# Weaving the first attention scores into the turning of keys and values, and moving one conditioning product

## The chip, the cores and the metric

The kernel runs on one core of a Trainium2 chip. The metric is the device time of one execution in microseconds (us). Six instruction streams run side by side and meet at semaphores: TensorE (PE in the rows; PEld is its weight load), VectorE (DVE), ScalarE (ACT), GpSimd (POOL) and SyncE (SP, which issues all DMAs here). Each stream is executed in the order in which it is written.

## The reference

One layer of a decoder on a prompt of 1024 tokens and on 8 sample rows that have caches of 2048 positions. With `mod` = silu(c) @ w_ada + b_ada, nine vectors per row:

```python
h = x * (1 + mod[:, 1]) + mod[:, 0]
x = layer_norm(ALPHA * x + 0.5 * mod[:, 2] * swiglu(h, ffn1...))
h = x * (1 + mod[:, 4]) + mod[:, 3]
out, k_a, v_a, k_b, v_b = mixer(h)            # attention, w_in and w_out
x = layer_norm(ALPHA * x + mod[:, 5] * out)
h = x * (1 + mod[:, 7]) + mod[:, 6]
x = layer_norm(ALPHA * x + 0.5 * mod[:, 8] * swiglu(h, ffn2...))
```

The mixer has 8 heads "A" (three dilated windows, merged by their softmax denominators) and 8 query heads "B" (window of 128, 2 key and value heads, learned sinks), both with a relative bias. It returns, besides the output, the keys and values of the prompt and of the samples, which are outputs of the kernel too. All is float32.

## The kernel before, in words

Activations lie transposed in SBUF: 8 tiles of 128 features by 1032 columns (1024 prompt tokens and 8 samples), in three groups of 344 columns. A float32 product is three matmuls of rounded halves: Hhi with Whi, Hlo with Whi, Hhi with Wlo (`mm3`, L211 to L213). The weights come as RAW tiles by DMA; ScalarE makes Whi (L309), GpSimd Wlo (L313), and `W[...].ready` then frees the RAW slot for the next fetch.

**First feed-forward part.** It has 11 chunks of two hidden tiles. A chunk is six units (hidden tile j, column group g), each 48 matmuls into a pair of psum banks (`up_pe`, L345); the pairs alternate, so a unit waits until the unit two before it has been read: ScalarE makes SIL from one bank (L400), VectorE the product GF (L436). Then come 24 short products for the way down. For the later thirds of the conditioning (`mod` 2 to 8) the product silu(c) @ w_ada is cut into halves of 24 matmuls (`ada_pe`, L539, rows of L546) that are put between the units. The first chunk alone holds two such halves: `ffn_pe` (L371) runs the first when `i == 3`, ahead of the fourth unit, and the second behind the sixth. Their operands are ADA tiles of 1 MB, three to a half, in three buffers: SyncE fetches the first half when the layer's input is complete (L1622, L1623), the second when the first half's last matmuls have read the buffers (`ada_fetch`, L532), and then the next chunk's RAW tiles (L305). ScalarE's order in a chunk is SIL and Ghi of each unit in turn; behind the third unit stand two splits of the next chunk's weights (`refill_after`, L408), which wait for those RAW tiles.

**From the projection to the attention.** Eighteen projection tiles land in projT. TensorE then turns the samples' rows (L1418; VectorE copies them into RS, step "rows2", L1474) and the keys and values of 8 blocks of 128 tokens (`kv_pe`, L1228): ten transposes a block, five for keys into two banks, five for values into two more. Even blocks use banks 0 to 3, odd ones banks 4 to 7. ScalarE copies the keys to KST (`kv_act`, four buffers, freed by the stores), VectorE the values to VT (`kv_dve`). SyncE stores each block when both have been copied (`kv_sp`, L1254).

The attention of the prompt runs over 40 units (8 of kind B, 32 of kind A). Unit u has one or two score steps (`scores_pe`, banks 0 to 3), VectorE adds the bias and finds the row maxima (`scores_dve`, L1013), ScalarE takes the exponential (`exp_act`, L1039), VectorE the reciprocals (`recip_dve`), GpSimd scales (`norm_unit_pool`, L1071), TensorE turns the result (`turn_pe`, L1086, banks 4 and 5) and multiplies it with the values. Before the loop over the units stand the scores of units 0 and 1 (four steps); the loop at unit u makes the scores of unit u + 2. The first score step on VectorE waits for the bias table BIASB and the sinks (`bb_in`).

**The samples' part.** VectorE makes the scores of the samples' own new keys (`samp_new_dve`, L1478) after the four steps. At the end of unit 0 in the loop `samp_max_dve` (L1492) adds the samples' bias table and these scores; it waits for `samp_tables` and for `new_in` (L1500). The new scores change their layout through DRAM: `samp_new_sp` (L1353) stores SNEWT to new_rows, waits, and loads SV from it. SyncE's order there is:

```python
table_b_sp(sp)
samp_outs_sp(sp)
for b in range(TB):
    kv_sp(sp, b)
for n in range(3):
    samp_values_sp(sp, n)
samp_tables_sp(sp)
samp_new_sp(sp)
table_a_sp(sp)
```

`samp_values_sp` issues four loads each (SK), `samp_tables_sp` six (who, the sinks, SBIAS).

Of the kernel before, what the change touches and what calls it, by code (L numbers as in the profile page):

```python
# [9 lines left out]
P = 128  # L10
# [5 lines left out]
TB = TP // P  # L16
# [6 lines left out]
HD = 64  # L23
NH = 8
PT = 18
TQA, TQB, TKA, TKB, TVA, TVB = 0, 4, 8, 12, 13, 17
# [88 lines left out]
def build(nc, io):  # L115

    ctx = ExitStack()
    with ctx:
        arena = Arena(nc)

        def sem(name):
            return ctx.enter_context(nc.semaphore(name))
# [248 lines left out]
        def ffn_pe(pe, x, r, ub, db, units, ada=(), norm=None, down0=0, fresh=False,  # L371
                   late_norm=None):

            for i, (j, g) in enumerate(units):
                if i == 3 and len(ada) == 2:
                    ada_pe(pe, *ada[0])
                if g == 0:
                    pe.wait_ge(x.w.ready, 6 * r + 3 + 2 * (j + 1))
                up_pe(pe, x, r, ub + i, j, g, i, fresh)
                if i == 0 and late_norm is not None:  # L380
                    var_pe(pe, late_norm, NG - 1)
            if ada:
                ada_pe(pe, *ada[-1])
            pe.wait_ge(x.w.ready, 6 * r + 3 + 6)
            for g in range(len(units) // 2):
                if norm is not None and g == 2:
                    mean_pe(pe, norm, 0)
                pe.wait_ge(x.g_ready, ub + units.index((1, g)) + 3)
                for d in range(KT):
                    v = KT * g + d  # L390
                    if norm is not None and v == 2 * KT + 2:
                        mean_pe(pe, norm, 1)
                    down_pe(pe, x, db + v, d, g, bank[4 + (down0 + v) % 3])
                    if v == 2 and ada and ada[-1][2]:
                        ada_turn_pe(pe, ada[-1][0])
# [570 lines left out]
        def scores_pe(pe, u, st):  # L966
            if u >= UNITS or st >= steps(u):
                return
            m, i = STEP_AT[u] + st, u % TB
            r = m % 2  # L970
            if m >= 2:
                pe.wait_ge(s_read, 2 * (m - 1))
            queries = slice(i * P, (i + 1) * P)
            if is_b(u):
                n = (min(i, 1) + 1) * P
                for t in (2 * st, 2 * st + 1):
                    for e in range(2):
                        h = slice(HD * e, HD * e + HD)
                        last = pe.matmul(bank[2 * e + r][:, (t % 2) * 2 * P:(t % 2) * 2 * P + n],
                                         projT[h, TQB + t, queries], projT[h, TKB, (i + 1) * P - n:(i + 1) * P],  # L980
                                         start=True, stop=True)
            else:
                t, first = u // TB - 1, 512 * st
                n = min(512, (i + 1) * P - first)
                for e in range(2):
                    h = slice(HD * e, HD * e + HD)
                    last = pe.matmul(bank[2 * e + r][:, 0:n], projT[h, TQA + t, queries],  # L987
                                     projT[h, TKA + t, first:first + n], start=True, stop=True)
            last.then_inc(s_done, 1)
# [60 lines left out]
        def recip_dve(dve, u):  # L1050
            if u >= UNITS:
                return
            dve.wait_ge(exp_done, 2 * u + 2)
            n = NH if is_b(u) else 2
            if is_b(u):
                dve.wait_ge(sink_exp, u + 1)
                dve.tensor_tensor(U_DEN[:, u % 3, :], U_DEN[:, u % 3, :], U_SINK[:, u % 3, :], ALU.add).then_inc(den_sum, 1)
                dve.wait_ge(den_sum, u + 1)
            dve.reciprocal(U_RDEN[:, u % 3, 0:n], U_DEN[:, u % 3, 0:n]).then_inc(rden_done, 1)  # L1059
# [116 lines left out]
        def attention_pe(pe):  # L1176
            for u in range(2):
                for st in range(2):
                    scores_pe(pe, u, st)
            for u in range(UNITS):  # L1180
                for half in range(2):
                    scores_pe(pe, u + 2, half)
                    turn_pe(pe, u, half)
                    if u == 7 and half == 0:
                        samp_out_pe(pe)
                values_pe(pe, u - 1)
                if u == 2:
                    samp_rows_turn_pe(pe)
                if 3 <= u < 6:
                    samp_values_pe(pe, range(3 * u - 9, min(3 * u - 6, NS)))  # L1190
            values_pe(pe, UNITS - 1)

        def attention_dve(dve):
            for u in range(2):
                for st in range(2):
                    scores_dve(dve, u, st)
            samp_new_dve(dve)
            recip_dve(dve, 0)
            for u in range(UNITS):
                scores_dve(dve, u + 2, 0)  # L1200
                turn_evac(dve, u, 0)
                scores_dve(dve, u + 2, 1)
                recip_dve(dve, u + 1)
                turn_evac(dve, u, 1)
                outs_dve(dve, u - 1)
                if u in SAMPLE_STEPS:
                    SAMPLE_STEPS[u](dve)
            outs_dve(dve, UNITS - 1)

        def attention_act(act):  # L1210
            for u in range(2):
                for e in range(2):
                    exp_act(act, u, e)
            for u in range(UNITS):
                for half in range(2):
                    turn_evac(act, u, half)
                for e in range(2):
                    exp_act(act, u + 2, e)
                outs_act(act, u - 1)
                if u == 0:  # L1220
                    samp_act_run(act)
# [3 lines left out]
                norm_unit_pool(pool, u)  # L1225


        def kv_pe(pe, b):  # L1228

            if b == 1:  # L1230
                pe.wait_ge(samp_dve, samp_at["rows2"])
            if b >= 2:
                pe.wait_ge(k_evac, b - 1)
                pe.wait_ge(v_evac, b - 1)
            for which, tiles in enumerate((list(range(TKA, TKA + 4)) + [TKB], list(range(TVA, TVA + 4)) + [TVB])):
                for n, t in enumerate(tiles):
                    last = pe.transpose(bank[4 * (b % 2) + 2 * which + n // 4][:, (n % 4) * P:(n % 4 + 1) * P],
                                        projT[:, t, b * P:(b + 1) * P], ident[:, :])
            last.then_inc(kv_turned, 1)

        def kv_act(act, b):
            act.wait_ge(kv_turned, b + 1)
            if b >= 4:
                act.wait_ge(k_stored[b % 4], 16)
            act.activation(KST[b % 4][:, 0:512], bank[4 * (b % 2)], ACT.Copy)
            act.activation(KST[b % 4][:, 512:640], bank[4 * (b % 2) + 1][:, 0:P], ACT.Copy).then_inc(k_evac, 1)

        def kv_dve(dve, b):
            dve.wait_ge(kv_turned, b + 1)
            low, high = bank[4 * (b % 2) + 2], bank[4 * (b % 2) + 3]  # L1250
            dve.tensor_copy(VT[:, b, 0:NH, 0:HD], low.rearrange("p (h a) -> p h a", a=HD))
            dve.tensor_copy(VT[:, b, NH:, 0:HD], high[:, 0:P].rearrange("p (h a) -> p h a", a=HD)).then_inc(v_evac, 1)

        def kv_sp(sp, b):  # L1254

# [208 lines left out]
        def samp_keys_dve(dve):  # L1464
            dve.wait_ge(samp_pe, 1)
            for k in range(2):
                last = dve.tensor_copy(RS[:, k * 512:(k + 1) * 512], bank[6 + k][0:NS, :])
            samp_step(dve, "rows1", last)
            for n in range(NS):
                samp_sum_dve(dve, n)  # L1470
            dve.wait_ge(samp_pe, 2)
            for k in range(2):
                dve.tensor_copy(RS[:, (2 + k) * 512:(3 + k) * 512], bank[6 + k][0:NS, :])
            samp_step(dve, "rows2", dve.tensor_copy(RS[:, 4 * 512:], bank[5][0:NS, 0:2 * P]))  # L1474
            for b in range(TB):
                kv_dve(dve, b)

        def samp_new_dve(dve):  # L1478
            def step(name, ins):
# [259 lines left out]
        def _(act):  # L1739
# [49 lines left out]
            for t in range(6, PT):  # L1789
                tile_act(act, t // 2, t % 2, t + 2 < PT)  # L1790
                if 9 <= t < 9 + NS:
                    spread_act(act, t - 9)
            for b in range(TB):
                kv_act(act, b)
            attention_act(act)
            for q in range(2):
                split_hi(act, "wout", WOUT_SLOT[q], q % 2, q // 2)
# [152 lines left out]
        def _(pe):  # L1950
# [58 lines left out]
                    spread_pe(pe, t - 9)  # L2009
            pe.wait_ge(q_copied, NS)  # L2010
            samp_rows_pe(pe, range(8, PT))
            for b in range(TB):
                kv_pe(pe, b)
            pe.wait_ge(k_evac, TB)
            pe.wait_ge(v_evac, TB)
            samp_scores_pe(pe)
            attention_pe(pe)
            for d in range(KT):
                tile_pe(pe, "wout", wout_done, wout_evac, d // 2, d % 2, WOUT_SLOT[d], mix_split if d == 0 else None)
# [56 lines left out]
```

## Time and profile before

| | |
|---|---|
| time, median of 3 runs | 2267.2 us (2265.6 to 2269.57) |
| profiled execution's own time | 2266.84 us |
| its span | 2265.1 us |
| TensorE busy | 2161.6 us, 95% of the span |
| TensorE weight loads | 1976.8 us, 87% |
| VectorE / ScalarE / GpSimd busy | 778.9 / 580.7 / 614.4 us |
| mean granted TensorE clock | 0.986 |

Busy shares are averages over the whole span. The chain of waits tells which work ended last at each moment; where an engine's row names a releaser in brackets, the engine stood idle for that long before the row, and the releaser ended the wait. A row that merges several instructions gives the start of the first and the length from there to the end of the last.

### The profile page before, as it was taken

What the parts mean: (1) busy time and instruction counts of PE and PEld (TensorE: products, weight loads), DVE (VectorE), ACT (ScalarE), POOL (GpSimd) and SP (SyncE); (2) the same over time, 40 slices, a digit from 0 to 9 for tenths busy, and PEclk for the clock granted to TensorE, in tenths of its full rate; (3) what the DMA queues carried; (4) which work ended last, traced back from release to release, by engine and by line L of the source; (5) the groups of instructions that cost most, each with busy time, mean ns of one, the idle gap of its engine ahead of it and who ended that gap; (6) DMA issues with size and microseconds to landing.
All of it is one profiled execution on the core that took longest, in us unless ns stands there. A gap on an engine that the chain in (4) does not pass through costs nothing.

```text
span 2265.1 us, 33136 instructions
## 1 busy us (share of the span) xinstructions
PE 2161.6 (95%) x13244; PEld 1976.8 (87%) x13244; DVE 778.9 (34%) x1709; ACT 580.7 (26%) x1071; POOL 614.4 (27%) x397
## 2 busy tenths in 40 slices
PE   6799999999999998999979989999999999999997
PEld 2689999999999997998844449899999999999995
DVE  1532122321223229202365652751222211222327
ACT  2311111112111123422265561361111111111114
POOL 1232322223222230124233333132323232323210
PEclk8899999999999999999989999999999999999999
DMA  8372222321321110413242012111111111111002
GB/s 288 131 231 94 84 66 93 112 93 38 112 93 38 47 38 19 148 47 108 101 169 106 1 38 66 38 47 48 56 37 56 37 56 37 56 37 56 28 1 75
DMA packets 168942, 171.36 MB, mean 76 GB/s; under 512 B 14370, under 2 KB 130834, under 8 KB 168324
## 3 DMA queue, kind: packets, MB, share of 16 engines
q1 hardware_dynamic: 168836, 169.84, 23.2%
q8 instruction: 80, 1.31, 0.2%
q14 instruction: 26, 0.21, 0.0%
HBM read 156.91 MB, written 19.20 MB: 78 GB/s over the span
## 4 chain that ended last, share of the span: by engine, by line
PE 87%; DVE 6%; ACT 2%; issue 2%; SPq 2%; DMA 1%; POOL 0%; DVEq 0%; ACTq 0%
PE psum L211 26%; PE psum L213 25%; PE psum L212 25%; PE psum L1086 2%; PE psum L546 2%; PE psum L1145 1%; PE psum L987 1%; DVE NT L694 1%; PE psum L1443 1%; DMA ADA<-in_w_ada 1%; SPq L499 1%; PE psum L644 1%; DVE Y L659 1%; DVE Y L679 1%; PE psum L1136 1%
## 5 line engine op out<-in xcount | busy, mean ns | idle before, releaser
L211 PE MATMUL psum<-Hhi,Whi 128*128 128x344 f32 x2736 | 878.7, 321 | 19.5 <-DVE Hlo L703 10.3
L213 PE MATMUL psum<-Hhi,Wlo 128*128 128x344 f32 x2736 | 875.2, 320 | 0.0
L212 PE MATMUL psum<-Hlo,Whi 128*128 128x344 f32 x2736 | 874.4, 320 | 0.0
L313 POOL TENSOR_TENSOR Wlo<-RAW,Whi 128x1024 fp32r<-128x1024 f32 x158 | 383.2, 2446 | 696.9 <-ACT Whi L309 696.3
L211 PEld LDWEIGHTS psum<-Hhi,Whi 128*128 128x128 f32 x2736 | 515.9, 189 | 29.9 <-issue 23.0
L213 PEld LDWEIGHTS psum<-Hhi,Wlo 128*128 128x128 f32 x2736 | 515.6, 188 | 0.0
L212 PEld LDWEIGHTS psum<-Hlo,Whi 128*128 128x128 f32 x2736 | 514.9, 188 | 0.3
L436 DVE TENSOR_TENSOR GF<-SIL,psum 128x344 f32<-128x344 f32 x132 | 67.6, 512 | 902.7 <-ACT SIL L400 900.1
L443 DVE SCALAR_TENSOR_TENSOR Y<-psum,G,Y 128x344 f32<-128x344 f32 (+1 forms) x528 | 301.2, 573 | 180.5 <-PE psum L213 180.5
L211 PE MATMUL psum<-Ghi,Whi 128*128 128x344 f32 x1056 | 340.2, 322 | 2.4 <-DVE Y L443 2.4
L212 PE MATMUL psum<-Glo,Whi 128*128 128x344 f32 x1056 | 338.0, 320 | 0.0
L213 PE MATMUL psum<-Ghi,Wlo 128*128 128x344 f32 x1056 | 337.2, 319 | 0.0
L477 POOL TENSOR_TENSOR Glo<-GF,Ghi 128x344 fp32r<-128x344 f32 x132 | 126.1, 956 | 719.9 <-ACT Ghi L406 719.9
L309 ACT ACTIVATE Whi<-RAW 128x1024 fp32r<-128x1024 f32 x158 | 159.4, 1048 | 524.1 <-PE psum L213 455.3
L400 ACT ACTIVATE SIL<-psum 128x344 f32<-128x344 f32 x132 | 60.3, 457 | 683.6 <-PE psum L213 683.6
L211 PEld LDWEIGHTS psum<-Ghi,Whi 128*128 128x128 f32 x1056 | 198.0, 187 | 11.2 <-issue 7.5
L213 PEld LDWEIGHTS psum<-Ghi,Wlo 128*128 128x128 f32 x1056 | 198.8, 188 | 0.0
L212 PEld LDWEIGHTS psum<-Glo,Whi 128*128 128x128 f32 x1056 | 198.3, 188 | 0.4
L1086 PEld LDWEIGHTS psum<-ident,SLOT 128*128 128x128 f32 x408 | 45.7, 146 | 62.3 <-POOL SLOT L1074 30.5
L1086 PE MATMUL psum<-ident,SLOT 128*128 128x128 f32 x408 | 64.3, 293 | 26.6 <-POOL SLOT L1074 10.7
L406 ACT ACTIVATE Ghi<-GF 128x344 fp32r<-128x344 f32 x132 | 65.0, 493 | 86.9 <-DVE GF L436 86.9
L1074 POOL TENSOR_SCALAR SLOT<-SLOT,U_RDEN 128x128 f32<-128x128 f32 (+7 forms) x64 | 46.9, 745 | 81.8 <-DVE U_RDEN L1059 81.8
(192 smaller groups left out, 1312.0 us busy)
## 6 DMA issues: line engine op xcount, KB each, us to landing
ADA<-in_w_ada SPq DMA_DIRECT2D x38, 1024.0 KB, 9.6
RAW<-in_ffn_wg SPq DMA_DIRECT2D x44, 512.0 KB, 3.8
RAW<-in_ffn_wu SPq DMA_DIRECT2D x44, 512.0 KB, 3.7
RAW<-in_ffn_wd SPq DMA_DIRECT2D x44, 512.0 KB, 3.7
RAW<-in_w_in SPq DMA_DIRECT2D x36, 256.0 KB, 3.2
SK<-in_cache_a_k SPq DMA_DIRECT2D x24, 256.0 KB, 3.5
SK<-in_cache_a_v SPq DMA_DIRECT2D x24, 256.0 KB, 3.7
joint_rows<-joint_heads SPq DMA_DIRECT2D x1, 4608.0 KB, 27.7
```

Source lines behind the costliest of these rows:

```text
L211: pe.matmul(out, whi, xhi, start=first, stop=False)
L212: pe.matmul(out, whi, xlo, start=False, stop=False)
L213: return pe.matmul(out, wlo, xhi, start=False, stop=last)
L309: act.activation(Whi[slot][:, :, :], RAW[raw][:, :, :], ACT.Copy).then_inc(W[phase].hi, 1)
L313: pool.tensor_tensor(Wlo[slot][:, :, :], RAW[raw][:, :, :], Whi[slot][:, :, :].bitcast(F32), ALU.subtract).then_inc(W[phase].ready, 1)
L400: act.activation(SIL[i % 2][:, :], bank[2 * (i % 2)][:, 0:TG], ACT.Silu).then_inc(x.silu_done, 1)
L406: act.activation(Ghi[j][:, group(g)], GF[i % 2][:, :], ACT.Copy).then_inc(x.g_hi, 1)
L436: dve.tensor_tensor(GF[i % 2][:, :], SIL[i % 2][:, :], bank[2 * (i % 2) + 1][:, 0:TG], ALU.mult).then_inc(x.gf_done, 1)
L443: last = dve.scalar_tensor_tensor(Y[:, d, cols], bk[:, 0:n], G9[:, d, 0:1], Y[:, d, cols], ALU.mult, ALU.add)
L477: pool.tensor_tensor(Glo[j][:, group(g)], GF[i % 2][:, :], Ghi[j][:, group(g)].bitcast(F32), ALU.subtract).then_inc(x.g_ready, 1)
L1074: pool.tensor_scalar(s, s, U_RDEN[:, u % 3, e:e + 1], 1.0, ALU.mult, ALU.mult).then_inc(normed, 1)
L1086: last = pe.transpose(bank[4 + p % 2][:, j * P:(j + 1) * P], slot(u, e)[:, c:c + P], ident[:, :])
```

## The change

Two edits. In `ffn_pe` the first of the first chunk's two conditioning halves stands before the fifth unit instead of the fourth. And the turning of keys and values moves from between projection and attention into the attention's head: on every engine, the score steps of units 0 and 1 alternate with four blocks each. Keys now use banks 4 and 5 and values banks 6 and 7 in every block, with a semaphore of their own for turned keys; a block's keys are turned when the keys of the block before have been copied, and likewise its values. The first block, not the second, waits for "rows2". The samples' old scores are turned after the last block as before; the reciprocals of unit 0 stand between VectorE's copies of blocks 5 and 6. SyncE's and GpSimd's programs are the same text.

```diff
             for i, (j, g) in enumerate(units):
-                if i == 3 and len(ada) == 2:
+                if i == 4 and len(ada) == 2:
                     ada_pe(pe, *ada[0])
...
         def attention_pe(pe):
             for u in range(2):
                 for st in range(2):
                     scores_pe(pe, u, st)
+                for b in range(4 * u, 4 * u + 4):
+                    kv_pe(pe, b)
+            pe.wait_ge(k_evac, TB)
+            pe.wait_ge(v_evac, TB)
+            samp_scores_pe(pe)
             for u in range(UNITS):
...
         def attention_dve(dve):
                 for st in range(2):
                     scores_dve(dve, u, st)
+                for b in range(4 * u, 4 * u + 4):
+                    if b == 6:
+                        recip_dve(dve, 0)
+                    kv_dve(dve, b)
             samp_new_dve(dve)
-            recip_dve(dve, 0)
             for u in range(UNITS):
...
         def attention_act(act):
             for u in range(2):
                 for e in range(2):
+                    for b in (4 * u + 2 * e, 4 * u + 2 * e + 1):
+                        kv_act(act, b)
                     exp_act(act, u, e)
...
         def kv_pe(pe, b):
-            if b == 1:
+            if b == 0:
                 pe.wait_ge(samp_dve, samp_at["rows2"])
-            if b >= 2:
-                pe.wait_ge(k_evac, b - 1)
-                pe.wait_ge(v_evac, b - 1)
-            for which, tiles in enumerate((list(range(TKA, TKA + 4)) + [TKB], list(range(TVA, TVA + 4)) + [TVB])):
-                for n, t in enumerate(tiles):
-                    last = pe.transpose(bank[4 * (b % 2) + 2 * which + n // 4][:, (n % 4) * P:(n % 4 + 1) * P],
-                                        projT[:, t, b * P:(b + 1) * P], ident[:, :])
+            else:
+                pe.wait_ge(k_evac, b)
+            for n, t in enumerate(list(range(TKA, TKA + 4)) + [TKB]):
+                last = pe.transpose(bank[4 + n // 4][:, (n % 4) * P:(n % 4 + 1) * P], projT[:, t, b * P:(b + 1) * P], ident[:, :])
+            last.then_inc(k_turned, 1)
+            if b:
+                pe.wait_ge(v_evac, b)
+            for n, t in enumerate(list(range(TVA, TVA + 4)) + [TVB]):
+                last = pe.transpose(bank[6 + n // 4][:, (n % 4) * P:(n % 4 + 1) * P], projT[:, t, b * P:(b + 1) * P], ident[:, :])
             last.then_inc(kv_turned, 1)
...
```

`kv_act` waits for `k_turned` and reads banks 4 and 5, `kv_dve` reads banks 6 and 7; the old loops over `kv_pe`, `kv_act` and `kv_dve` and the old place of `samp_scores_pe` are taken out.

## Rows read from the trace of the kernel before

**Rows 1.** The page: chain that ended last, shares of the span by engine.
```profile
PE 87%; DVE 6%; ACT 2%; issue 2%; SPq 2%; DMA 1%; POOL 0%; DVEq 0%; ACTq 0%
```
**Rows 2.** TensorE's timeline, 77 to 125 us: start, length, engine, line, work, [idle before, releaser].
```profile
77.00 0.39 PE L211 MATMUL psum<-Hhi,Whi 128*128 128x344 f32 x1 [2.94 <-DVE Hlo L703]
...
84.47 0.32 PE L213 MATMUL psum<-Hhi,Wlo 128*128 128x344 f32 x1
93.45 6.56 PE L546 MATMUL psum<-ADA,siluT 128*32 128x512 f32 x24 [8.66 <-DMA ADA<-in_w_ada]
...
116.31 0.42 PE L211 MATMUL psum<-Hhi,Whi 128*128 128x344 f32 x1 [1.03 <-DVE GF L436]
...
124.05 3.63 PE L546 MATMUL psum<-ADA,siluT 128*32 128x512 f32 x24
```
**Rows 3.** Stretches: window, length, busy of the five engines, granted clock, DMA share, GB/s.
```profile
75.00:85.00 10.00, 7.79 (x48) 7.53 (x48) 8.05 (x18) 7.45 (x13) 1.99 (x1) 1.00 0.12 33
...
93.40:96.00 2.60, 2.55 (x10) 0.67 (x13) 0.00 (x0) 0.00 (x0) 0.00 (x0) 0.50 0.00 0
```
**Rows 4.** SyncE's timeline, 82 to 103 us (the first row spans both halves' issues).
```profile
82.55 18.94 SPq L536 DMA_DIRECT2D ADA<-in_w_ada  x6
101.54 0.73 SPq L305 DMA_DIRECT2D RAW<-in_ffn_wg  x1
```
**Rows 5.** ScalarE's timeline, 112 to 116 us.
```profile
112.50 1.06 ACT L309 ACTIVATE Whi<-RAW 128x1024 fp32r<-128x1024 f32 x1 [24.63 <-DMA RAW<-in_ffn_wg]
...
115.28 0.44 ACT L400 ACTIVATE SIL<-psum 128x344 f32<-128x344 f32 x1
```
**Rows 6.** VectorE's timeline, 1120 to 1150 us.
```profile
1120.65 0.28 DVE L1252 COPY VT<-psum 128x128 f32<-128x128 f32 x1
...
1122.40 0.69 DVE L1251 COPY VT<-psum 128x512 f32<-128x512 f32 x1 [0.38 <-PE psum L1237]
...
1128.09 0.28 DVE L1252 COPY VT<-psum 128x128 f32<-128x128 f32 x1
1129.94 0.17 DVE L1002 TENSOR_SCALAR nsink<-sinkb 128x8 f32<-128x8 f32 x1 [1.57 <-PE psum L979]
...
1132.56 0.48 DVE L1013 CUSTOM_DVE_ANT_0 SLOT<-psum,BIASB,nsink 128x256 f32<-128x256 f32 x1
...
1136.00 0.67 DVE L1484 TENSOR_TENSOR NEW<-RS 8x512 f32<-8x512 f32 x1
...
1138.62 0.17 DVE L1057 TENSOR_TENSOR U_DEN<-U_DEN,U_SINK 128x8 f32<-128x8 f32 x1
...
1146.78 0.80 DVE L1501 TENSOR_TENSOR SR<-SBIAS,SV 64x3 f32<-64x3 f32 x1
```
**Rows 7.** SyncE's timeline: three loads in a quiet stretch, then 1120 to 1145 us.
```profile
1018.82 1.29 SPq L1322 DMA_DIRECT2D SK<-in_cache_a_k  x3
...
1120.10 0.36 SPq L1258 DMA_DIRECT2D out_ak_prompt<-KST  x1
...
1129.19 0.59 SPq L1258 DMA_DIRECT2D out_ak_prompt<-KST  x1
...
1131.88 1.39 SPq L1322 DMA_DIRECT2D SK<-in_cache_a_v  x3
...
1142.02 0.48 SPq L1356 DMA_DIRECT2D new_rows<-SNEWT  x1
1143.84 1.15 SPq L1359 DMA_DIRECT2D SV<-new_rows  x2
```
**Rows 8.** The tile SV, 1110 to 1160 us: its loads from issue to landing.
```profile
DMA to landing us min/median/max: 2.2/2.2/2.3
```
**Rows 9.** DMA issues, 1115 to 1116.2 us: line, count, KB each, us to landing.
```profile
sinkb<-in_sinks SPq DMA_DIRECT2D x1, 4.0 KB, 5.2
```
**Rows 10.** TensorE's timeline, 1116 to 1134 us.
```profile
1116.83 1.25 PE L1237 MATMUL psum<-ident,projT 128*128 128x128 f32 x10
...
1131.38 2.22 PE L979 MATMUL psum<-projT 64*128 64x256 f32 x16 [1.03 <-DVE U_NEG L1013]
```

More of the change, by code:

```diff
@@ L1225, in attention_pool @@
                 norm_unit_pool(pool, u)
+        k_turned = sem("k_turned")
         def kv_pe(pe, b):
-            if b == 1:
+            if b == 0:
                 pe.wait_ge(samp_dve, samp_at["rows2"])
-            if b >= 2:
-                pe.wait_ge(k_evac, b - 1)
-                pe.wait_ge(v_evac, b - 1)
-            for which, tiles in enumerate((list(range(TKA, TKA + 4)) + [TKB], list(range(TVA, TVA + 4)) + [TVB])):
-                for n, t in enumerate(tiles):
-                    last = pe.transpose(bank[4 * (b % 2) + 2 * which + n // 4][:, (n % 4) * P:(n % 4 + 1) * P],
-                                        projT[:, t, b * P:(b + 1) * P], ident[:, :])
+            else:
[7 more added lines that the diff above has]
+                last = pe.transpose(bank[6 + n // 4][:, (n % 4) * P:(n % 4 + 1) * P], projT[:, t, b * P:(b + 1) * P], ident[:, :])
@@ L1239, in kv_pe @@
             last.then_inc(kv_turned, 1)
         def kv_act(act, b):
-            act.wait_ge(kv_turned, b + 1)
+            act.wait_ge(k_turned, b + 1)
             if b >= 4:
                 act.wait_ge(k_stored[b % 4], 16)
-            act.activation(KST[b % 4][:, 0:512], bank[4 * (b % 2)], ACT.Copy)
-            act.activation(KST[b % 4][:, 512:640], bank[4 * (b % 2) + 1][:, 0:P], ACT.Copy).then_inc(k_evac, 1)
+            act.activation(KST[b % 4][:, 0:512], bank[4], ACT.Copy)
+            act.activation(KST[b % 4][:, 512:640], bank[5][:, 0:P], ACT.Copy).then_inc(k_evac, 1)
@@ L1248, in kv_dve @@
         def kv_dve(dve, b):
             dve.wait_ge(kv_turned, b + 1)
-            low, high = bank[4 * (b % 2) + 2], bank[4 * (b % 2) + 3]
-            dve.tensor_copy(VT[:, b, 0:NH, 0:HD], low.rearrange("p (h a) -> p h a", a=HD))
-            dve.tensor_copy(VT[:, b, NH:, 0:HD], high[:, 0:P].rearrange("p (h a) -> p h a", a=HD)).then_inc(v_evac, 1)
+            dve.tensor_copy(VT[:, b, 0:NH, 0:HD], bank[6].rearrange("p (h a) -> p h a", a=HD))
+            dve.tensor_copy(VT[:, b, NH:, 0:HD], bank[7][:, 0:P].rearrange("p (h a) -> p h a", a=HD)).then_inc(v_evac, 1)
@@ L1474, in samp_keys_dve @@
             samp_step(dve, "rows2", dve.tensor_copy(RS[:, 4 * 512:], bank[5][0:NS, 0:2 * P]))
-            for b in range(TB):
-                kv_dve(dve, b)
         def samp_new_dve(dve):
@@ L1792, in _ @@
                     spread_act(act, t - 9)
-            for b in range(TB):
-                kv_act(act, b)
             attention_act(act)
@@ L2011, in _ @@
             samp_rows_pe(pe, range(8, PT))
[L2012 to L2016, printed above, removed]
             attention_pe(pe)
```

## The prediction

> **What bounds the kernel now.** I read the chain of waits first. Its shares [rows 1] put 87% of the span on TensorE, so a change elsewhere pays only where TensorE stands still and something else is the chain. The change touches two such places. For each I read TensorE's timeline for the gap, then the timelines of the engines that end it.
>
> *The conditioning half (84 to 124 us).* TensorE finishes its third unit of the first chunk at about 84.8, stands 8.66 us for the ADA load, and then needs 6.56 us for 24 matmuls [rows 2]. The same 24 take 3.63 us at 124.05 [rows 2]: after the gap the granted clock is 0.50, the lower of its two levels (1.2 GHz) [rows 3]. SyncE's second row [rows 4] matters: only after those 24 matmuls does it issue the second half of ADA and, behind it at 101.54, the next weights. ScalarE waits for these weights until 112.50 and only then does SIL of the fourth unit at 115.28 [rows 5]. The sixth unit needs that unit's psum pair back, so TensorE starts it at 116.31 [rows 2].
>
> *The turning and the first scores (1116 to 1150 us).* VectorE copies values until 1128.37 (1128.09 + 0.28), starts scores at 1129.94, ends the four score steps at 1136.00 and the samples' new scores at 1138.6, and at 1146.78 adds them (L1501) [rows 6]. What it adds there comes through SyncE: the last new_rows load starts about 1144.44 (two in 1143.84 to 1144.99, the second 0.55) and takes up to 2.3 us [rows 7, 8]: it lands at 1146.7, just before L1501. So this chain has no slack, and SyncE's queue holds it: its issue rows follow one another from the first stored block at 1120.10 to 1142.02 [rows 7]. All stores of keys and values stand in that queue ahead of the samples' loads, tables and new_rows.
>
> **Edit 1, the half one unit on.** Nothing is added; 24 matmuls change places with one unit (7.74 us, 116.31 to 124.05 [rows 2]). The load is issued by SyncE after the layer's input is ready and is not moved, so it still lands at 93.4. The fourth unit now runs from 84.8 to 92.5 in the gap; the half starts at 93.45 after only about 1 us of rest. A rest of 2.94 us before 77.00 left the granted clock at 1.00 [rows 2, 3], so I give the half 3.6 us and its end 97.1 instead of 100.0. This is all that SyncE sees: 2.9 us earlier, the next weights land at 109.6 and SIL of the fourth unit runs at 112.4. Behind ScalarE's waiting split stands that SIL, behind it VectorE's product, behind that TensorE's sixth unit, now possible at 113.4 instead of 116.31. But TensorE finishes the fifth unit at 97.1 + 7.7 = 104.8: the stall is not gone, it has moved two units on and is 8.6 us long again. After a rest that long the clock fell: 24 matmuls took 6.56 instead of 3.63, 2.9 us more [rows 2, 3]. The sixth unit pays this: 113.4 + 7.7 + 2.9 = 124.0, against 124.05. **Sum 0.0 us**; ends: -2.9 if the clock does not fall in the new rest, +0.5 if the slow part is a little longer than before.
>
> **Edit 2, the weave.** The operations are the same; their order and the banks change, so I schedule VectorE anew. Its first score step now comes before every copy and waits for the bias tables: sinkb is issued at 1115.56 and lands 5.2 us later [rows 9], at 1120.76. Queued behind this wait are the value copies, hence TensorE's turning and SyncE's stores. Durations:
>
> - scores of unit 0: 1129.94 to 1132.56, 2.62 us; of unit 1: to 1136.00, 3.44 us [rows 6];
> - one block's value copies: 0.89 us (0.69 + 0.28, overlapping);
> - one hop: two banks hold one block of values, so the next block's values are turned only after the copy. Before, block 1's copy ends at 1120.93 and block 3, same banks, starts at 1122.40 [rows 6]: 1.47 us with ten transposes. Ten take 1.25 us with their pipeline, some 1.1 in a row [rows 10]; five fewer leave 0.9 us.
>
> VectorE: scores of unit 0 end at 1123.38. Value 0 was turned meanwhile: 1124.27. Values 1 to 3 at 0.9 + 0.89: 1129.64. The scores of unit 1 are issued behind the last of these (16 matmuls 2.22 us, two steps of 1.1 [rows 10]; the first is ready at 1129.7): VectorE ends them at 1133.2. Value 4 is turned already: 1134.1. Value 5 with a hop: 1135.9. The moved reciprocals (two short steps, the first 0.17 us [rows 6], some 0.3 together) lie in a hop. Value 6: 1137.7; value 7: **1139.5**, against 1128.37. I take ScalarE's key copies and exponentials as hidden beside it; where one is late, the next values are turned late, which the late end below allows for with 0.2 us a hop.
>
> SyncE stores the last block only then. From the last store to the new_rows issue it has four stores, 12 value loads and 6 tables. Before, this took 1129.19 to 1142.02, 12.8 us, with the queue loaded [rows 7]; at the pace of a quiet one (three loads 1.29 us [rows 7], 0.46 an issue with the gaps) it is 22 x 0.46 = 10.1. The queue will be half empty: 11.4, between them. So new_rows starts at 1151.0, and the round trip, 1142.02 to 1146.7, puts its numbers in SBUF at 1155.7. VectorE itself is at that point by 1146.5 (1139.5, new scores 2.6, unit 2's scores 3.4 as unit 1's, reciprocals 0.3 and a psum copy 0.7 like a value copy): the weave hardly helps it, and it then waits 9 us in order, with the scores of unit 3 behind it, and behind these TensorE's turning and GpSimd's scaling. L1501 slips from 1146.78 to 1155.7: **+8.9 us**.
>
> Does something later absorb it? Behind L1501 VectorE has the samples' maxima, unit 3's scores, and the samples' probabilities to do in one row, and TensorE's next turning waits for these scores. What TensorE can do ahead during the wait (unit 3's scores into psum, unit 1's turning) is not what VectorE waits for. I give back nothing. Bounds: with no hop at all VectorE's sum is 1120.76 + 2.62 + 3.44 + 0.3 + 8 x 0.89 = 1134.2, and with a quiet queue the numbers land 10.1 + 4.7 later, at 1149.1, +2.3; with all six hops 0.2 longer (1140.7) and a loaded queue (12.8) at 1158.2, +11.4.
>
> SyncE's issue rows weigh most here: about half a microsecond each, in an unbroken row [rows 7]. The Trainium skill's page "DMA: Bandwidth & Descriptors", section "Issuing engines are not separate DMA queues", calls the time a sequencer spends on starting a DMA usually small beside the DMA itself. The trace does not agree here: 22 issues are the path. By that rule the slip would vanish; it is the third rival below.
>
> **Sum.** 0.0 + 8.9 on the profiled execution's 2266.84 us (span 2265.1 and 1.74 around it) is 2275.7; the median of the runs is 2267.2, 0.4 above it. Predicted: **2276**.
>
> **Rivals.**
>
> 1. *The clock stays high in the sixth unit.* Edit 1 then pays 2.9 us: 2273. For it: how long a rest must be lies between 2.94 and 8.66 us by these rows. Against: the new rest is 8.6, as long as the one that cost it.
> 2. *The turning needs no hops,* because TensorE and ScalarE are quick enough between VectorE's scores. The last block is stored at 1134.2 and new_rows comes 2.3 us late: 2269.5. For it: half the copies follow a score step. Against: 1.47 us measured for the double-banked hop.
> 3. *The queue is not the bound (not slower).* Place: SyncE between the last store and new_rows. If an issue costs next to nothing once nothing is queued ahead, new_rows starts when the new scores are there (1142.1) and lands at 1146.8, before VectorE needs it: 2267. It decides from issues under about 0.1 us each: 22 of them must fit into the 2.6 us of the new scores. Against: 0.43 us an issue in the quiet stretch too [rows 7].
>
> **How the numbers follow.** Forecast 73%; rival 1 8%, rival 2 8%, rival 3 7%; 4% for a gain that I do not see. A measurement of this kernel tells about 0.2%, 4.5 us, from no change. The forecast and rival 1 are slower by more than that: 81%. Rival 2 and nearly all of rival 3 are within it: 13%. Faster: 6%, from the unseen and rival 3 with edit 1 paying. The range, 2270 to 2279.5, reaches from rival 2 to past the late end of the queue (+11.4 on 2267.2); the forecast's own is 2273 to 2279.
>
> **What would show it.** Right: TensorE's gap before the ADA matmuls near 1 us, these at 3.6 us, a new gap of 8 to 9 us before the sixth unit with the clock at 0.50 after it, and the end of the chunk's second half where it was; VectorE idle from about 1147 to 1155 ahead of L1501, with SyncE's new_rows at about 1151 and the last value copy near 1139.5. Wrong: L1501 without idle time before it; the last value copy before 1135; the 24 matmuls of the second half moved by 2 us or more; or an attention stage that ends no later than before.

## The result: 9 us slower, as forecast, and the profile after

The changed kernel takes 2278.04 us in the median of 7 runs (2276.63 to 2284.97); the kernel before, beside it, 2268.89 (7 runs, 2265.6 to 2275.5). The ratio is 1.004, 95% interval 1.0027 to 1.0053, so 9.15 us slower (6.1 to 12). The profiled execution took 2279.89 us, its span 2278.1, at a mean granted clock of 0.983.

The chain of waits by engine, the line that answers to [rows 1]:

```profile
PE 86%; DVE 6%; SPq 2%; DMA 2%; ACT 2%; issue 2%; POOL 0%; DVEq 0%; ACTq 0%
```

TensorE has lost a hundredth of the span and DMA has gained one. That says only that some wait has grown; where, only the two places can tell.

**The conditioning half.** TensorE's timeline of the kernel after (start, length, engine, line, work, count, [idle before, releaser]), for [rows 2]:

```profile
92.78 3.63 PE L546 MATMUL psum<-ADA,siluT 128*32 128x512 f32 x24 [0.61 <-DMA ADA<-in_w_ada]
...
112.63 0.66 PE L211 MATMUL psum<-Hhi,Whi 128*128 128x344 f32 x1 [8.49 <-DVE GF L436]
...
122.13 3.63 PE L546 MATMUL psum<-ADA,siluT 128*32 128x512 f32 x24
```

The rest before the half has shrunk from 8.66 to 0.61 us and the half takes 3.63 instead of 6.56. But 8.49 us of rest now stand before the sixth unit, where 1.03 stood. The stall has moved two units on. To see what that is worth I count from SyncE's first ADA issue, since nothing of the change stands ahead of it; in the kernel after it is

```profile
80.84 17.03 SPq L536 DMA_DIRECT2D ADA<-in_w_ada  x6
```

and before it stood at 82.55 [rows 4], 1.7 us later. From this issue to the second half's start it is 41.29 us, and was 41.50: 0.2 us won. From half to half it is 29.35 us instead of 30.60, but the first half itself starts 11.94 us after the issue instead of 10.90, so that difference is no gain.

Stretches of the kernel after (window, length, busy of the five engines, granted clock, DMA share, GB/s), for [rows 3]:

```profile
112.00:114.00 2.00, 1.37 (x5) 1.37 (x6) 1.94 (x2) 0.86 (x3) 2.00 (x2) 0.50 0.21 60
114.00:116.00 2.00, 2.00 (x9) 2.00 (x8) 2.00 (x2) 0.00 (x0) 2.00 (x2) 0.50 0.85 225
116.00:118.00 2.00, 2.00 (x13) 2.00 (x12) 0.49 (x2) 0.49 (x1) 1.71 (x2) 0.86 0.61 240
```

The clock falls to 0.50, its lower level, in the new rest too, but is back within the window from 116 to 118. ScalarE's timeline, for [rows 5], shows what the sixth unit waited for: weights, then the split, then SIL.

```profile
108.82 1.06 ACT L309 ACTIVATE Whi<-RAW 128x1024 fp32r<-128x1024 f32 x1 [22.56 <-DMA RAW<-in_ffn_wg]
...
111.59 0.44 ACT L400 ACTIVATE SIL<-psum 128x344 f32<-128x344 f32 x1
```

**The turning and the first scores.** VectorE's timeline of the kernel after, for [rows 6]. Lines have shifted: L1251 and L1252 are now L1264 and L1265, L1498 is L1509, L1501 is L1512.

```profile
1120.44 0.17 DVE L1002 TENSOR_SCALAR nsink<-sinkb 128x8 f32<-128x8 f32 x1 [2.20 <-DMA sinkb<-in_sinks]
...
1125.33 0.69 DVE L1264 COPY VT<-psum 128x512 f32<-128x512 f32 x1 [1.42 <-PE psum L1252]
...
1129.11 0.69 DVE L1264 COPY VT<-psum 128x512 f32<-128x512 f32 x1 [0.86 <-PE psum L1252]
...
1139.47 0.28 DVE L1265 COPY VT<-psum 128x128 f32<-128x128 f32 x1
...
1146.05 0.64 DVE L1115 COPY PTB<-psum 128x512 f32<-128x512 f32 x1
...
1153.87 0.68 DVE L1509 TENSOR_TENSOR SR<-psum,SBIAS 64x512 f32<-64x512 f32 x1 [7.18 <-DMA SBIAS<-bias_heads]
1156.91 0.16 DVE L1512 TENSOR_TENSOR SR<-SBIAS,SV 64x3 f32<-64x3 f32 x1 [2.36 <-DMA SV<-new_rows]
...
1158.24 0.15 DVE L1517 TENSOR_TENSOR SV<-SV 64x1 f32<-64x1 f32 x1
...
1158.62 0.48 DVE L1013 CUSTOM_DVE_ANT_0 SLOT<-psum,BIASB,nsink 128x256 f32<-128x256 f32 x1
```

The last value copy ends at 1139.75 (before 1128.37). VectorE reaches the samples' sums at 1146.7 and stands there 7.18 us for a table and 2.36 us more for the new rows' numbers. Both come through SyncE, whose timeline answers to [rows 7]:

```profile
1114.73 0.38 SPq L1280 DMA_DIRECT2D BIASB<-bias_rows  x1
...
1139.83 0.33 SPq L1271 DMA_DIRECT2D out_ak_prompt<-KST  x1
...
1143.13 0.43 SPq L1336 DMA_DIRECT2D SK<-in_cache_b_v  x1
...
1148.13 0.58 SPq L1360 DMA_DIRECT2D who<-in_const_who  x1
...
1152.04 0.48 SPq L1369 DMA_DIRECT2D new_rows<-SNEWT  x1
...
1153.97 1.15 SPq L1372 DMA_DIRECT2D SV<-new_rows  x2
```

The last block's first store is issued 0.08 us after its last value copy; from there four stores, 12 value loads and six tables stand ahead of new_rows: 22 issues in 12.21 us, 0.55 each. VectorE's waits of the kernel after, 1112 to 1172 us (what waits, on what: total us, count, longest), put the table first:

```profile
DVE SR L1509 <- DMA SBIAS<-bias_heads: 7.2, 1, 7.2
DVE VT L1264 <- PE psum L1252: 5.7, 6, 1.4
...
DVE SR L1512 <- DMA SV<-new_rows: 2.4, 1, 2.4
DVE nsink L1002 <- DMA sinkb<-in_sinks: 2.2, 1, 2.2
```

The stage (first bias load issued) began at 1115.14 before and at 1114.73 after. The score step behind the samples' sums came at 1149.65 before (its row stands in the last section) and comes at 1158.62 now, 9.0 later; attention's last 32 matmuls begin at 1344.96 and 1352.99, 8.0 later.

The other 5 of the 13.0 us between the two spans come in stretches that the change doesn't touch. One is the same stretch of the output projection, 8 us apart; first the kernel before, then the kernel after (columns as above):

```profile
1355.00:1358.00 3.00, 3.00 (x21) 3.00 (x20) 3.00 (x8) 3.00 (x9) 0.00 (x0) 1.00 0.30 85
```

```profile
1363.00:1366.00 3.00, 3.00 (x13) 3.00 (x12) 3.00 (x9) 3.00 (x9) 0.00 (x0) 0.53 0.27 81
```

TensorE is busy in all of both, but gets through 21 matmuls at a clock of 1.00 and 13 at 0.53. The medians differ by 9.15 and each trace is one execution, so I don't count these 5 us to the change.

### The profile page after: what moved, and what is told of

Same layout as the page of the kernel before. It is cut to its first block, busy times and chain, and to the rows that moved or that the text cites. A ratio compares the mean times of both kernels' runs of the same rounds, so it can differ in the third digit from the quotient of the medians.

```text
span 2278.1 us, 33130 instructions
## 1 busy us (share of the span) xinstructions
PE 2166.2 (95%) x13244; PEld 1983.5 (87%) x13244; DVE 778.1 (34%) x1709; ACT 580.5 (25%) x1071; POOL 614.2 (27%) x397
## 4 chain that ended last, share of the span: by engine, by line
PE 86%; DVE 6%; SPq 2%; DMA 2%; ACT 2%; issue 2%; POOL 0%; DVEq 0%; ACTq 0%
PE psum L211 25%; PE psum L213 25%; PE psum L212 25%; PE psum L1086 2%; PE psum L546 2%; PE psum L1145 1%; PE psum L987 1%; DVE NT L694 1%; DMA ADA<-in_w_ada 1%; PE psum L1456 1%; SPq L499 1%; PE psum L644 1%; DVE Y L659 1%; DVE Y L679 1%; SPq L305 1%
## 5 line engine op out<-in xcount | busy, mean ns | idle before, releaser
L211 PE MATMUL psum<-Hhi,Whi 128*128 128x344 f32 x2736 | 881.1, 322 | 28.0 <-DVE Hlo L703 11.4
L211 PEld LDWEIGHTS psum<-Ghi,Whi 128*128 128x128 f32 x1056 | 198.0, 187 | 11.3 <-issue 7.5
```

The costliest lines, as they stand in the source:

```text
L211: pe.matmul(out, whi, xhi, start=first, stop=False)
```

## The experiments

The theory: edit 1 is worth about nothing, since what ends its stall is a weight load that it doesn't bring forward; edit 2 costs 9 us, since SyncE's queue in program order puts 22 issues between the last store and new_rows. The main rival: the weave itself is slow on VectorE or TensorE, and the queue only follows. Ratios are to runs of the kernel before on the same chip; its medians there were 2272.3 (the first, second, third and fifth kernel) and 2272.8 us (the others), and 0.001 is 2.3 us. The recorded ratio is not the quotient of the two medians; where they lie far apart, both are given.

**Each edit alone.** The first kernel is the kernel before with

```diff
-                if i == 3 and len(ada) == 2:
+                if i == 4 and len(ada) == 2:
```

> The kernel before with the first edit alone (the conditioning half ahead of the fifth unit). My theory: the half starts after 0.6 to 1 us of rest and takes 3.6 us, the stall comes back ahead of the sixth unit (8 to 9 us, ended by the product of the fourth unit, which waits behind ScalarE's weight split), and the slow clock is paid there: 0.0 us, between -0.5 and +0.5 against the kernel before. Rival (the clock stays high in the sixth unit): -2.9 us.

Measured: ratio 1.001 (0.9998 to 1.0023), 2274.15 us: +2.3 (−0.5 to +5.2). TensorE's timeline of this kernel:

```profile
93.55 3.63 PE L546 MATMUL psum<-ADA,siluT 128*32 128x512 f32 x24 [0.90 <-DMA ADA<-in_w_ada]
...
113.49 0.65 PE L211 MATMUL psum<-Hhi,Whi 128*128 128x344 f32 x1 [8.57 <-DVE GF L436]
...
123.23 3.63 PE L546 MATMUL psum<-ADA,siluT 128*32 128x512 f32 x24
```

From its first ADA issue (81.35) to the second half it is 41.88 us, 0.4 more than before, and the whole kernel shows no gain; the rival's −2.9 us lies outside the interval. The second is the kernel after with the half back in its old place (`i == 3`), so edit 2 alone.

> The changed kernel with the half back ahead of the fourth unit: the weave alone. My theory: all of the slowdown is here, +9 us against the kernel before (+8 to +10), new_rows issued near 1152 and VectorE idle for some 9 us ahead of the samples' sums. Rival (the two edits cost together, or the first one costs): under +5 us.

Measured: 1.004 (1.0026 to 1.0054), 2281.96 us: +9.1. In its trace new_rows is issued at 1153.58 and VectorE idles 7.35 and 2.38 us at the same two steps. Edit 2 alone loses as much as both together.

**The queue cleared.** The kernel after, with SyncE's old-value loads behind the samples' tables and new_rows:

```diff
             for b in range(TB): kv_sp(sp, b)
+            samp_tables_sp(sp); samp_new_sp(sp)
             for n in range(3): samp_values_sp(sp, n)
-            samp_tables_sp(sp); samp_new_sp(sp)
             table_a_sp(sp)
```

> The changed kernel, with the twelve loads of the samples' old values put behind new_rows in SyncE's order (tables and new_rows directly behind the last store). My theory (SyncE's queue sets the slip): new_rows is issued at about 1145.4 instead of 1152.0, VectorE resumes 6.6 us earlier, so 2.6 us slower than the kernel before. Rival (the four banks and VectorE's new order are the cost, whatever SyncE does): no change against the changed kernel, +9 us against the kernel before. The old values are needed some 25 us later and cost nothing in either.

Measured: 1.0012 (0.9997 to 1.0027), 2274.92 us: +2.7 (−0.7 to +6.1). SyncE's timeline and then VectorE's, of this kernel:

```profile
1113.81 0.38 SPq L1280 DMA_DIRECT2D BIASB<-bias_rows  x1
...
1144.54 0.48 SPq L1369 DMA_DIRECT2D new_rows<-SNEWT  x1
```

```profile
1146.16 0.68 DVE L1509 TENSOR_TENSOR SR<-psum,SBIAS 64x512 f32<-64x512 f32 x1 [0.38 <-DMA SBIAS<-bias_heads]
1149.21 0.16 DVE L1512 TENSOR_TENSOR SR<-SBIAS,SV 64x3 f32<-64x3 f32 x1 [2.37 <-DMA SV<-new_rows]
```

Twelve issues taken out bring new_rows 6.6 us nearer to the stage's start (30.73 us after it instead of 37.31), and the 7.18 us of idle time before L1509 become 0.38; the 2.4 us before L1512 stay. The queue is the cause. The weave's other work is unchanged in this kernel, so the rival explains at most the rest.

**The last four stores behind as well.**

```diff
-            for b in range(TB): kv_sp(sp, b)
+            for b in range(4): kv_sp(sp, b)
+            samp_tables_sp(sp); samp_new_sp(sp)
+            for b in range(4, TB): kv_sp(sp, b)
             for n in range(3): samp_values_sp(sp, n)
-            samp_tables_sp(sp); samp_new_sp(sp)
```

> The changed kernel, with SyncE's order: stores of blocks 0 to 3, tables, new_rows, stores of blocks 4 to 7, old values. My theory: the tables start when the last values are turned (about 1138.8 in the changed kernel's time), new_rows goes out at about 1142.6, its numbers land at 1147.4, where VectorE then is anyway: VectorE resumes 9.4 us earlier than in the changed kernel, -0.2 us against the kernel before (-1.5 to +1.5). So the weave itself gives nothing once the queue is out of its way. Rival (the weave saves time that the queue only hid): -3 us or more against the kernel before. Rival (the narrower banks cost by themselves): +3 us or more.

Measured: 1.0011 (1.0001 to 1.002), 2274.21 us: +2.5 (+0.2 to +4.5). The expectation missed: with no wait left the kernel should have been level with the one before. Its SyncE and VectorE timelines:

```profile
1115.22 0.38 SPq L1280 DMA_DIRECT2D BIASB<-bias_rows  x1
...
1144.42 0.48 SPq L1369 DMA_DIRECT2D new_rows<-SNEWT  x1
```

```profile
1121.69 0.17 DVE L1002 TENSOR_SCALAR nsink<-sinkb 128x8 f32<-128x8 f32 x1 [2.97 <-DMA sinkb<-in_sinks]
...
1148.51 0.67 DVE L1509 TENSOR_TENSOR SR<-psum,SBIAS 64x512 f32<-64x512 f32 x1
1149.22 0.81 DVE L1512 TENSOR_TENSOR SR<-SBIAS,SV 64x3 f32<-64x3 f32 x1
...
1151.20 0.67 DVE L1517 TENSOR_TENSOR SV<-SV 64x1 f32<-64x1 f32 x1
```

No idle time is left before either step, yet VectorE comes to L1512 34.0 us after the stage's start; before, it came to L1501 at 31.64. So the weave without the queue's delay is no gain. Whether it costs something by itself, as the second rival has it (+3 us or more), stays open: the interval holds that too, the medians lie only 1.4 us apart, and VectorE's arrival scatters by as much as the difference (33.8 us in the old order of work, in the last experiment below, where the scores began later).

**What ends edit 1's stall.** If the sixth unit waits for weights behind ADA's second half, fetching them ahead of it should let edit 1 pay. The kernel before with edit 1 and

```diff
             ada_fetch(sp, 4, 0, 0)
+            ffn_fetch_chunk(sp, ffn[1], 1, range(0, 3))
             ada_fetch(sp, 4, 1, 1)
...
-            ffn_fetch_chunk(sp, ffn[1], 1)
+            ffn_fetch_chunk(sp, ffn[1], 1, range(3, 6))
```

> The kernel before with the first edit, and the first three weight tiles of the second chunk fetched between the two conditioning halves' loads instead of behind both. My theory (the moved stall is the wait of ScalarE's split for these weights): they land near 96, SIL of the fourth unit follows at about 97, the sixth unit follows the fifth without a rest and at the high clock, and the second half starts near 112.5 instead of 124: -11 us against the kernel before. Rival (the stall ahead of the sixth unit has another cause, or the loads then delay the second half as much): 0 to -3 us.

Measured: 0.9947 (0.9932 to 0.9963), 2258.98 us: 12 us faster than the kernel before (8.4 to 15.4). Its SyncE, ScalarE and TensorE timelines:

```profile
83.23 1.48 SPq L536 DMA_DIRECT2D ADA<-in_w_ada  x3
84.76 0.79 SPq L305 DMA_DIRECT2D RAW<-in_ffn_wg  x1
...
100.74 1.47 SPq L536 DMA_DIRECT2D ADA<-in_w_ada  x3
```

```profile
97.17 1.06 ACT L309 ACTIVATE Whi<-RAW 128x1024 fp32r<-128x1024 f32 x1 [8.60 <-DMA RAW<-in_ffn_wg]
...
99.93 0.44 ACT L400 ACTIVATE SIL<-psum 128x344 f32<-128x344 f32 x1
```

```profile
95.42 5.33 PE L546 MATMUL psum<-ADA,siluT 128*32 128x512 f32 x24 [2.39 <-DMA ADA<-in_w_ada]
...
115.97 3.63 PE L546 MATMUL psum<-ADA,siluT 128*32 128x512 f32 x24
```

The weights are issued at 84.76 instead of 101.54 [rows 4], SIL runs at 99.93 instead of 115.28 [rows 5], and no rest stands before the sixth unit. The second half starts 32.74 us after the first ADA issue, against 41.50 before: 8.8 us of the gain are seen here, within the interval; this execution, 2266.84 us, is the slowest of the six, and its first half still took 5.33 us. Is it the load order alone? The same order with the half in its old place (`i == 3`):

> The kernel before with the three weight tiles fetched between the two conditioning halves' loads, and the half in its old place ahead of the fourth unit. My theory (the first edit and the loads' order pay only together): the wait for ADA stays where it was, about 1 us longer as the loads share the bandwidth, the sixth unit's 1 us of rest goes: 0 us against the kernel before (-1.5 to +1.5). Rival (the loads' order alone is what paid): -8 us or more.

Measured: 1.0004 (0.999 to 1.0018), 2273.49 us. There TensorE rests 7.48 us before the first half, 1.2 less than before and not about 1 more as expected, and needs 5.97 us for it: from the first ADA issue (81.49) to the second half 39.99 us, 1.5 less than before, and no gain in all. Neither the order (+0.9) nor the place (+2.3) helps alone; together they give 12 us. Each leaves one of the two stalls.

**Both orders in the kernel after**, the fourth kernel's and the fifth's:

> The changed kernel with both new orders of SyncE: three weight tiles between the two conditioning halves, and tables and new_rows ahead of the last four stores and the old values. My theory: the two repairs are in stages far apart and add up: -0.2 - 11 to -12, so some 11 to 12 us faster than the kernel before. Rival: the sum is smaller by more than 3 us.

Measured: 0.9962 (0.9947 to 0.9976), 2261.18 us: by the ratio 8.6 us faster than the kernel before (5.5 to 12.0), by the two medians 11.7. TensorE's second half starts 18.85 us after the first (112.13 and 93.28). The 11 to 12 us expected lie at the end of the interval, and the fifth kernel's −12.0 and the fourth's +2.5, which add to −9.5, lie inside it. So both repairs pay together; whether 2 to 3 us are lost in the sum isn't settled. The lowest median is the fifth's (edit 1 with the new load order, without the weave), but the two were not run beside each other and their intervals overlap.

**The old values behind, in the old order of work.** The same move as in the third kernel, made in the kernel before, to see whether that move is worth something by itself:

> The kernel before, with the twelve loads of old values behind new_rows in SyncE's order. My theory (in the kernel before the queue and VectorE arrive together at the samples' sums): new_rows goes out at 1138.7, as soon as the new scores are there, and lands 3 to 4 us ahead of need; VectorE adds it at the same time as before: 0 us (-1 to +1). Rival (the queue alone held that point): -2 us or more.

Measured: 1.0002 (0.999 to 1.0013), 2272.66 us. The numbers land about 4 us before VectorE needs them, and nothing is gained: before, the queue was just in time, as [rows 6, 7] had it. That the queue alone "holds" this point of the kernel before is therefore too strong: VectorE itself comes no earlier. So what the third kernel won back is the change's loss and no free gain.

The whole stage tells the same. From its start to attention's last 32 matmuls it is 238.3 us in the kernel after and 239.8 in the second experiment's, both with the weave behind the full queue. With the queue cleared it is 230.7, 231.2 and 229.7 us (third, fourth and seventh). In the five traces of the old order of work it is 228.9 to 236.4, 229.8 in the kernel before; so the loss stands out of this scatter, and a cost of the weave itself does not.

## Why the prediction was right

The forecast was 2276.0 with +8.9 in all; measured are 2278.04 and +9.15. Step by step:

- *The half, 0.0 predicted; from the first ADA issue −0.2 in the kernel after and +0.4 alone.* The rest moved as described: 0.61 us before the half (about 1 predicted), 8.49 before the sixth unit (8.6). But the zero is two misses of about 1 us that cancel. The load was not moved, and yet the half started 11.94 us after its issue instead of 10.90; all six traces with the half in the new place have 11.9 to 12.2 us there and the four with the old place 10.9 to 11.3, and why stays open. The slow part, on the other hand, was oversized: the sixth unit took 9.50 us (112.63 to 122.13) instead of 7.74, so 1.8 us lost and not 2.9, with the clock at 0.50 until about 116. The bounds, −2.9 to +0.5, held. In the trace's own time the second half came 1.92 us earlier, close to the 2 us that were named as a sign of being wrong; 1.7 of them lie ahead of the change. Rival 1 is refuted by the clock's rows. That the weight load behind ADA's second half is what TensorE waits for was only argued there; the fifth kernel shows it.
- *VectorE's last value copy, 1139.5 predicted, 1139.75.* The hops exist (rival 2 is refuted): VectorE waited 5.7 us in six of them, 0.95 each; 0.9 was taken.
- *SyncE's 22 issues, 11.4 predicted, 12.21 measured.* A half-empty queue was hardly quicker than the loaded one (12.8 [rows 7]); 0.55 us an issue, between the quiet 0.46 and the loaded 0.58 and nearer to the latter. New_rows came at 1152.04 (1151.0), its numbers to L1512 at 1156.91 (1155.7). Rival 3 is refuted twice: by these rows, and by the third kernel, where 12 issues moved away bring new_rows 6.6 us nearer, 0.55 each again. The Trainium skill's page "DMA: Bandwidth & Descriptors", section "Issuing engines are not separate DMA queues", says that the time a sequencer spends on starting a DMA is usually small beside the DMA itself. For one DMA the trace doesn't contradict it: 0.55 us to start, where the loads of SV took 2.2 to land [rows 8]. That the slip would vanish by this sentence was the prediction's own step and does not follow: it is the row of 22 starts that adds up.
- *Nothing given back later: wrong, 1.2 us were given back.* L1512 came 10.1 us later than L1501 did (10.5 from the stage's start), but the next score only 9.0: the short steps between took 1.71 us instead of 2.87. Their rows are in the last section. Another 0.9 us was gone by the attention's end (+8.0).
- *VectorE itself at that point by 1146.5: too early.* The sum left out L1498's 0.7 us, a step that stands before L1501. At 1146.69 VectorE begins to wait already ahead of L1498's counterpart L1509; with the queue cleared it arrives at L1512 34.0 us (fourth kernel) and 33.2 us (seventh) into the stage, where the kernel before had 31.64 and the last experiment's, in the old order, 33.8. That the weave "hardly helps" VectorE held.

So the mechanism and its place stood, and the close total is partly luck: in edit 1 two misses of about 1 us cancel, and in edit 2 a queue and hops 1.2 us dearer than taken stand against 1.2 us given back behind them. Of the 2.0 us between 2276 and 2278.04, 1.7 are the kernel before itself: 2267.2 went into the forecast, 2268.89 was measured beside the result. That the wait showed mostly at L1509 and not at L1512 is the same queue: L1509 needs the tables in SBIAS, and their loads stand among the 22 issues.

## To carry to other kernels

SyncE issues its DMAs in program order. When a producer that it waits for becomes later, everything listed behind that wait goes out only after it and after all the issues between, here 22 at 0.55 us. So put a load that somebody is about to wait for ahead of transfers that are needed later: here twelve loads of old values. Moving the last four blocks' stores as well took the rest of the wait away but showed no further gain in time; and the keys' stores among them are needed too, since VectorE waits for them before it clears the samples' probabilities (L1525 to L1527 of the kernel after). And before moving work out of a stall, follow what ends the stall that comes next: moving the half gained nothing until the load behind the second stall was moved as well, and then 12 us.

## Not expected of the hardware

**Rests of nearly one length, different clocks.** At the start of the output projection TensorE rests as long in both kernels; rows of the kernel before, then of the kernel after:

```profile
1352.99 0.40 PE L211 MATMUL psum<-Hhi,Whi 128*128 128x344 f32 x1 [2.22 <-DVE Hlo L1173]
```

```profile
1361.03 0.40 PE L211 MATMUL psum<-Hhi,Whi 128*128 128x344 f32 x1 [2.23 <-DVE Hlo L1173]
```

Two us later the clock is 1.00 in the one and 0.53 in the other, as the stretches of the output projection above show. In the fifth kernel a rest of 2.39 us was followed by a lower clock at once, where rests of 2.94 [rows 2] and, in the same kernel, 2.97 us before the third unit left it at 1.00. Stretches of that kernel, the third unit and then the half:

```profile
77.70:80.00 2.30, 2.30 (x15) 2.30 (x16) 2.30 (x7) 1.91 (x4) 0.00 (x0) 1.00 0.00 0
95.40:98.00 2.60, 2.58 (x15) 0.98 (x18) 0.00 (x0) 0.83 (x1) 0.00 (x0) 0.74 1.19 290
```

Of the longer rests before the third unit, 3.20 us in the second experiment's kernel was followed by a clock of 0.50 from 78 to 80 us, and 4.00 us in the kernel after by 0.50 from 76 to 78. So a rest's length alone does not tell whether the clock falls, and the bounds of 2.94 and 8.66 us that rival 1 took from two rests don't hold; what decides stays open here.

**Two of VectorE's smallest steps are longer beside GpSimd.** VectorE's rows of the kernel before, between L1501 and the next score, and GpSimd's of the same time:

```profile
1147.50 0.14 DVE L1502 TENSOR_TENSOR SR<-SBIAS,SV 64x1 f32<-64x1 f32 x1
...
1148.75 0.67 DVE L1506 TENSOR_TENSOR SV<-SV 64x1 f32<-64x1 f32 x1
...
1149.65 0.48 DVE L1013 CUSTOM_DVE_ANT_0 SLOT<-psum,BIASB,nsink 128x256 f32<-128x256 f32 x1
```

```profile
1145.67 3.74 POOL L1071 TENSOR_TENSOR SLOT<-SLOT,U_RDEN 128x1024 f32<-128x1024 f32 x2 [4.53 <-DVE U_RDEN L1059]
```

With GpSimd's scaling running until 1149.41, L1501 [rows 6] took 0.80 us and L1506 0.67. In the kernel after GpSimd's scaling starts at 1146.21 and is over by 1149.95, before L1512, and the same two steps take 0.16 and 0.15. In the fourth experiment's kernel it ran from 1148.11 to 1151.85 and they took 0.81 and 0.67; in the third's it ended at 1149.05 and L1512, at 1149.21, took 0.16. The long steps end where a GpSimd instruction ends. In the kernel before, the first of the two scaling instructions ends at 1147.56 and L1501 at 1147.58, the second at 1149.41 and L1506 at 1149.42; in the fourth experiment's, 1151.85 and 1151.87. L1502 took 0.14 in between: it starts at 1147.50, where the one instruction gives way to the other. So these steps seem to stand until GpSimd's instruction is done. The four traces agree; no experiment was made on it alone.
